# Decoder trunk on 8 cores: the samples' values in four column groups, and a batch of their own in the norm

## The chip, the cores and the metric

One Trainium2 chip, one program on its 8 cores. Each core computes one prompt of 2048 tokens and 16 of the 128 sample tokens; the cores exchange nothing. The metric is the device time of the slowest core, in microseconds.

## The reference, cut to what matters

Four layers over a stream x. In each, `h = RMSNorm(x)*(1+scale(c)) + shift(c)` is projected by one wide matrix into the inputs of three token mixers, whose outputs are projected, gated by sigmoids of h and added to x through an output projection. The change lies in mixer B's values:

```
v = _layernorm(jax.nn.gelu(b_v), lnv_g, lnv_b)      # b_v = h @ w_in[:, values], 512 columns
y_b = _spatial_gate(u, v, sgu_w, sgu_b) * silu(b_g)
y_a = a_b * short_conv(a_c * a_h) * silu(a_g)       # mixer A, which comes right behind it here
```

A prompt's v is mixed over chunks of 128 tokens. A sample is one token, so its v is only scaled.

## The kernel before, in words

Everything but the values is kept with features on the partitions and tokens along the free axis. A layer is computed in two units, `h == 0` (tokens 0 to 1023, tiles of 512 and 512 columns) and `h == 1` (tokens 1024 to 2047 and the 16 samples, tiles of 384, 384 and 272 columns, the last with 256 tokens and the samples).

A unit's order on every engine is: values (V), mixer A for four feature groups m, mixer C for four groups g, the chunk mixing and mixer B's gates, the merge, the output projection. The program is written out per engine (`pe`, `act`, `dve`, `pool`, `sp`); the engines meet at semaphores, and the class `Plan` counts ahead of time which value of which semaphore each step has to wait for. Each engine does its list strictly in order.

**Values.** For each block of 128 tokens, `pe` (L686) makes 8 products over the 8 chunks of the contraction (`KC = 8`): the tokens are the stationary operand, the 512 weight columns stream, and the result is a bank of 128 x 512. In `h == 1` a ninth block holds the 16 samples: again 8 products of 512 streamed columns, with 16 stationary columns. `act` applies Gelu from the bank to a temporary (L937). `dve` normalizes in batches, blocks 0 to 3 and then blocks 4 to 8: statistics per block (L1250, L1251), one chain of ten small operations per batch for the inverse root (L1254, `guess`, two `newton`), one scaling per block (L1261), and for block 7 and the samples another to `v7` and `vS` (L1265).

**Mixer A.** For each m and each tile, `pe` makes four groups of 8 products (L603), in the order gate `p_ag`, `p_ah`, `p_ac`, `p_ab`. `act` takes `p_ag` (Silu, L954) and `p_ah` (a copy, L957). `dve` multiplies `p_ac` by the copy (L1291), `act` does the first tap of the convolution (L960), `dve` the other two (L1295, L1297), the product with `p_ab` (L1300) and the product with the gate (L1303).

**Banks.** PSUM has a ring of seven banks (`bank`) and one aside. The ring is handed out in program order: a group may begin when the group seven places ahead of it has been read. So with (m, tile) as a name, `p_ac(0,2)` waits for the reader of `p_ab(0,0)`, which is L1300 of tile (0,0); `p_ah(1,0)` waits for L1291 of tile (0,1); and `p_ac(1,0)` waits for L1300 of tile (0,1). The temporaries are a ring of ten, handed out in the same way.

**Mixer C.** For g = 0 to 3, `pe` makes the inputs (L603), `act` copies them, `dve` scans and subtracts (L1177, L1185), and `pe` multiplies the result by a small matrix (L628).

## Time and profile before

| | |
|---|---|
| median of 3 runs | 2746.35 us (2364.05, 2746.35, 2758.99) |
| the profiled execution | 2366.26 us |
| its span, core 3 | 2364.7 us (the 8 cores: 2355.7 to 2364.7) |
| outside the span | 1.6 us |
| mean granted TensorE clock | 0.994 on core 3, 0.994 to 0.999 on all |
| TensorE busy | 2320.6 us, 98% of the span |
| VectorE, ScalarE, GpSimd busy | 69%, 36%, 5% |

Every duration used below comes from the profiled execution, core 3. L686 is line 686 of the kernel before. PE is TensorE, PEld its weight loads, DVE VectorE, ACT ScalarE. A row of the timeline has its start and its length in us; the end of a matmul record lies about 0.17 us behind the moment at which the next one has begun, since products are pipelined, so times between starts are used for TensorE. A bracket behind a row gives the idle time before it and what ended it. The chain is the sequence of work that ended last, each piece with its start and its length.

### The profile page before, as it was taken

How to read it: one execution, taken by the hardware profiler on the slowest of the kernel's cores; microseconds unless marked ns; L12 is line 12 of the kernel's file. 1: busy time of each engine (PE TensorE's matmuls, PEld its weight loads, DVE VectorE, ACT ScalarE, POOL GpSimd, SP SyncE). 2: the span in 40 equal slices, each digit the busy share in tenths (PEclk: the TensorE clock that was granted, in tenths of full speed). 3: DMA queues.
4: the chain of work that ended last, by engine and by line, in shares of the span. 5: the costliest groups of instructions: out<-in, count | busy, mean ns of one | idle time of the engine just before them, and what ended most of it. 6: DMA issues, size and time to landing. Idle time of an engine off the chain costs nothing.

```text
span 2364.7 us, 44165 instructions; the slowest of 8 cores (2355.7 to 2364.7 us)
## 1 busy us (share of the span) xinstructions
PE 2320.6 (98%) x14324; PEld 1298.2 (55%) x14324; DVE 1625.0 (69%) x3297; ACT 856.6 (36%) x1606; POOL 115.0 (5%) x209
## 2 busy tenths in 40 slices
PE   4999999999999999999999999999999999999998
PEld 1444446666544445666654444566664444466666
DVE  4775676866767667776676667776676766778776
ACT  3433232433324324343233333343323433334335
POOL 0000000000000000000000000000000000000002
PEclk7999999999999999999999999999999999999999
DMA  8774555654455344564444536365543333545344
GB/s 182 139 158 76 99 112 98 102 94 90 85 95 90 71 85 95 96 105 86 80 90 74 105 63 118 75 93 103 95 87 75 72 72 72 106 78 73 59 104 127
DMA packets 54718, 223.50 MB, mean 95 GB/s; under 512 B 15008, under 2 KB 23072, under 8 KB 30944
## 3 DMA queue, kind: packets, MB, share of 16 engines
q0 software_dynamic: 27216, 194.52, 46.8%
q1 hardware_dynamic: 27280, 26.15, 3.8%
q8 instruction: 122, 2.00, 0.4%
q14 instruction: 100, 0.82, 0.1%
HBM read 405.14 MB, written 12.00 MB: 176 GB/s over the span
## 4 chain that ended last, share of the span: by engine, by line
PE 93%; DVE 3%; DMA 2%; issue 1%; ACT 0%; DVEq 0%; SPq 0%; ACTq 0%; POOLq 0%
PE bk L603 63%; PE bk L794 14%; PE bk L812 8%; PE bk L686 5%; DMA sb_xT<-xp 1%; PE bk L840 1%; PE side L612 1%; PE bk L628 1%; PE bk L757 1%; DMA sb_slot<-wa 0%; DVE sb_tmp L1177 0%; DVE sb_pm L1185 0%; DVE sb_xT L1200 0%; DVE sb_tmp L1407 0%; DVE sb_tmp L1078 0%
## 5 line engine op out<-in xcount | busy, mean ns | idle before, releaser
L603 PE MATMUL bk<-sb_hT,sb_slot 128*128 128x512 bf16 (+2 forms) x8960 | 1658.3, 338 | 3.5 <-DVE sb_hT L1205 1.3
L603 PEld LDWEIGHTS bk<-sb_hT,sb_slot 128*128 128x128 bf16 x8960 | 872.5, 98 | 689.5 <-issue 9.3
L1007 ACT ACTIVATE sb_tmp<-bk 128x512 f32<-128x512 f32 (+2 forms) x480 | 246.9, 514 | 696.1 <-PE bk L603 632.0
L1407 DVE SCALAR_TENSOR_TENSOR sb_tmp<-sb_tmp,bk 128x512 f32<-128x512 f32 (+2 forms) x480 | 277.6, 583 | 299.5 <-PE bk L794 259.5
L812 PE MATMUL bk<-sb_mg,sb_slot 128*128 128x512 bf16 (+2 forms) x1088 | 196.3, 343 | 0.0
L1516 POOL DMA_DIRECT2D sb_slot<-wm x160 | 85.2, 533 | 1930.4 <-PE bk L603 1429.0
L812 PEld LDWEIGHTS bk<-sb_mg,sb_slot 128*128 128x128 bf16 x1088 | 106.4, 98 | 88.7
L960 ACT ACTIVATE sb_tmp<-sb_zbuf,sb_colsT 128x512 f32<-128x512 f32 (+2 forms) x80 | 58.2, 728 | 234.0 <-DVE sb_zbuf L1291 234.0
L794 PE MATMUL bk<-sb_yA,sb_slot 128*128 128x384 bf16 (+2 forms) x640 | 137.8, 338 | 0.0
L794 PE MATMUL bk<-sb_yC,sb_slot 128*128 128x384 bf16 (+2 forms) x640 | 137.8, 338 | 0.0
L794 PE MATMUL bk<-sb_yB,sb_slot 128*128 128x384 bf16 (+2 forms) x640 | 137.8, 338 | 0.0
L873 ACT ACTIVATE sb_hT<-sb_tmp,sb_modT 128x384 bf16<-128x384 f32 (+2 forms) x144 | 87.3, 626 | 116.8 <-DVE sb_tmp L1111 116.8
L686 PE MATMUL bk<-sb_slot,sb_hT 128*128 128x512 bf16 (+1 forms) x544 | 120.2, 379 | 0.0
L1414 DVE TENSOR_TENSOR sb_mg<-sb_tmp,sb_tmp 128x512 bf16<-128x512 f32 (+2 forms) x160 | 94.3, 589 | 29.4 <-DVE sb_tmp L1407 29.4
L1414 DVE TENSOR_TENSOR sb_tmp<-sb_tmp,sb_tmp 128x512 f32<-128x512 f32 (+2 forms) x160 | 94.2, 589 | 17.4 <-DVE sb_tmp L1407 0.9
L1458 DVE SCALAR_TENSOR_TENSOR sb_xT<-bk,sb_modT,sb_xT 128x512 f32<-128x512 f32 (+2 forms) x136 | 88.9, 655 | 22.6 <-PE bk L812 21.9
L1295 DVE SCALAR_TENSOR_TENSOR sb_tmp<-sb_zbuf,sb_colsT,sb_tmp 128x512 f32<-128x512 f32 (+2 forms) x80 | 51.5, 644 | 61.5 <-ACT sb_tmp L960 61.4
L794 PEld LDWEIGHTS bk<-sb_yB,sb_slot 128*128 128x128 bf16 x640 | 62.6, 98 | 49.1
L794 PEld LDWEIGHTS bk<-sb_yA,sb_slot 128*128 128x128 bf16 x640 | 62.6, 98 | 49.1
L794 PEld LDWEIGHTS bk<-sb_yC,sb_slot 128*128 128x128 bf16 x640 | 62.6, 98 | 49.1
L686 PEld LDWEIGHTS bk<-sb_slot,sb_hT 128*128 128x128 bf16 (+1 forms) x544 | 52.6, 97 | 64.7 <-issue 2.1
L1111 DVE SCALAR_TENSOR_TENSOR sb_tmp<-sb_xT,sb_gsP,sb_rstd 128x384 f32<-128x384 f32 (+2 forms) x144 | 87.4, 626 | 0.0
(162 smaller groups left out, 1752.2 us busy)
## 6 DMA issues: line engine op xcount, KB each, us to landing
sb_slot<-wm POOLq DMA_DIRECT2D x160, 1024.0 KB, 9.1
sb_slot<-wa POOLq DMA_DIRECT2D x24, 1024.0 KB, 8.8
yp<-sb_xT SPq DMA_DIRECT2D x4, 1024.0 KB, 10.0
sb_xT<-xp SPq DMA_DIRECT2D x3, 1024.0 KB, 30.6
sb_xT<-xp SPq DMA_DIRECT2D x2, 1536.0 KB, 25.2
sb_xT<-xp SPq DMA_DIRECT2D x1, 2048.0 KB, 10.5
sb_lnv<-lnv SPq DMA_DIRECT2D x8, 256.0 KB, 9.1
yp<-sb_xT SPq DMA_DIRECT2D x4, 512.0 KB, 3.2
```

Of the source, the lines that this page charges most:

```text
L603: ins = e.matmul(bk, weights(kc), self.hT[:, kc, c0:c0 + wd], start=kc == 0, stop=kc == KC - 1)
L686: ins = e.matmul(bk[0:rows, :], self.hT[:, kc, c0:c0 + rows], w[:, kc * 512:(kc + 1) * 512], start=kc == 0, stop=kc == KC - 1)
L794: ins = e.matmul(bk[:, 0:n], block(base + 8 + k4), self.yb[br][:, k4, c0:c0 + n], start=k4 == 0, stop=k4 == 3)
L812: ins = e.matmul(bk[:, 0:n], w[:, b * 128:(b + 1) * 128], self.mg[:, kc, c0:c0 + n], start=kc == 0, stop=kc == KC - 1)
L873: e.activation(out=self.hT[:, kc, c0:c0 + n_p], in_=got("tmp", "hx", l, h, ti, kc)[:, 0:n_p], func=AF.Identity, bias=self.modT[:, l % 2, k ...
L960: e.activation(out=acc[:, 0:n_p], in_=self.zbuf[m % 2][:, 2 + c0:2 + c0 + n_p], func=AF.Identity, bias=cb, scale=w2).then_inc(S["a_cv"], 1)
L1007: e.activation(out=gt[:, 0:n], in_=got("bank", "p_gt", *k)[:, 0:n], func=AF.Tanh, scale=0.5).then_inc(S["gt"], 1)
L1111: e.scalar_tensor_tensor(out=t[:, 0:n_p], in0=self.xT[:, kc, x0:x0 + n_p], scalar=self.gsP[:, kc:kc + 1], in1=self.rstd[:, c0:c0 + n_p], o ...
L1407: e.scalar_tensor_tensor(out=gt[:, 0:n], in0=gt[:, 0:n], scalar=1.0, in1=got("bank", "p_br", *k)[:, 0:n], op0=ALU.add, op1=ALU.mult).then_ ...
L1414: e.tensor_tensor(out=o, in0=acc[:, 0:n], in1=gt[:, 0:n], op=ALU.add).then_inc(S["mg"], 1)
L1458: e.scalar_tensor_tensor(out=self.xT[:, j, x0:x0 + n_p], in0=bk[:, 0:n_p], scalar=self.modT[:, l % 2, 16 + j, 0:1], in1=self.xT[:, j, x0:x ...
L1516: e.dma_start(out=self.slots[f % NSLOT][:, :], in_=src).then_inc(self.w_in[f % NSLOT], 16)
```

## The change

Only the samples' block (block 8, `h == 1`) and the batches of the norm change; it happens once in each of the four layers.

- TensorE: the 8 products of the samples' block go to four column groups of the array by `kc % 4`, each group's results to 16 partitions of the same bank from partition 0, 32, 64 and 96 on. Each group sums two chunks of the contraction, so four partial sums ("quarters") are left in the bank.
- ScalarE: copies quarters 1, 2 and 3 to temporaries, waits for VectorE's sum, and then applies Gelu to it, now from SBUF to SBUF.
- VectorE: adds the four quarters in three additions (`samples_sum`). It does so within the norm of blocks 4 to 7, between their statistics and their chain of small operations. The first two additions are followed by a wait for their own end.
- The norm has three batches in `h == 1`: blocks 0 to 3, blocks 4 to 7, and the samples alone. The third is done after tile (0,0) of mixer A, behind L1303 and ahead of L1291 of tile (0,1).
- The bank of block 8 and the two extra temporaries are free once the sum is made; the scaled `vS` is awaited as `v_n` of batch 2.

```diff
--- before.py
+++ after.py
@@ -66,7 +66,7 @@
 
 def batches_of(h):
     b = blocks_of(h)
-    return (b[0:4], b[4:])
+    return (b[0:4], b[4:8]) + ((b[8:],) if h == 1 else ())
 
 
 def after(l, h):
@@ -261,9 +261,15 @@
             self.take("small", "v", (l, h, bi), ("v_n", l, h, bi))
             for blk, rows, c0 in batch:
                 k = (l, h, blk)
-                group("p_v", k, ("v_ge",) + k, (f,))
+                group("p_v", k, ("v_ge",) + k if blk < 8 else ("v_sum", l), (f,))
                 out = h == 1 and blk >= 7
                 self.tmp("v", k, ("v_n", l, h, bi) if out else ("vb",) + k)
+                if blk == 8:
+                    for q in (2, 3):
+                        self.tmp("v_q", (l, q), ("v_sum", l))
+                    for q in (1, 2, 3):
+                        mark("v_part", l, q)
+                    mark("v_sum", l)
                 mark("v_ge", *k)
                 if blk < 8:
                     mark("vb", *k)
@@ -683,7 +689,11 @@
                             e.wait_ge(*at("hs", l))
                     bk = bank("p_v", l, h, blk)
                     for kc in range(KC):
-                        ins = e.matmul(bk[0:rows, :], self.hT[:, kc, c0:c0 + rows], w[:, kc * 512:(kc + 1) * 512], start=kc == 0, stop=kc == KC - 1)
+                        if blk < 8:
+                            ins = e.matmul(bk[:, :], self.hT[:, kc, c0:c0 + rows], w[:, kc * 512:(kc + 1) * 512], start=kc == 0, stop=kc == KC - 1)
+                        else:
+                            q = kc % 4 * 32
+                            ins = e.matmul(bk[q:q + NS, :], self.hT[:, kc, c0:c0 + rows], w[:, kc * 512:(kc + 1) * 512], start=kc < 4, stop=kc >= 4, tile_position=(0, q))
                     ins.then_inc(S["p_v"], 1)
                     if (l, h) == (0, 0):
                         if blk == 0:
@@ -934,7 +944,15 @@
                 for blk, rows, c0 in blocks_of(h):
                     g = tile("tmp", "v", l, h, blk)
                     e.wait_ge(*at("p_v", l, h, blk))
-                    e.activation(out=g[0:rows, :], in_=got("bank", "p_v", l, h, blk)[0:rows, :], func=AF.Gelu_apprx_tanh).then_inc(S["v_ge"], 1)
+                    bk = got("bank", "p_v", l, h, blk)
+                    if blk < 8:
+                        e.activation(out=g[:, :], in_=bk[:, :], func=AF.Gelu_apprx_tanh).then_inc(S["v_ge"], 1)
+                    else:
+                        for q in (1, 2, 3):
+                            part = g if q == 1 else tile("tmp", "v_q", l, q)
+                            e.activation(out=part[0:NS, :], in_=bk[q * 32:q * 32 + NS, :], func=AF.Copy).then_inc(S["v_part"], 1)
+                        e.wait_ge(*at("v_sum", l))
+                        e.activation(out=g[0:NS, :], in_=g[0:NS, :], func=AF.Gelu_apprx_tanh).then_inc(S["v_ge"], 1)
                     if (l, h) == (0, 0):
                         k = (0, 0, blk % 4, blk // 4)
                         t = tile("tmp", "yc_b", *k)
@@ -1234,6 +1252,16 @@
         raw_gate(1, 3)
         first_h(1)
 
+        def samples_sum(l):
+
+            a = got("tmp", "v", l, 1, 8)[0:NS, :]
+            e.wait_ge(*at("v_part", l, 1))
+            step(e.tensor_tensor(out=a, in0=got("bank", "p_v", l, 1, 8)[0:NS, :], in1=a, op=ALU.add), "d_samp")
+            e.wait_ge(*at("v_part", l, 2))
+            step(e.tensor_tensor(out=a, in0=a, in1=got("tmp", "v_q", l, 2)[0:NS, :], op=ALU.add), "d_samp")
+            e.wait_ge(*at("v_part", l, 3))
+            e.tensor_tensor(out=a, in0=a, in1=got("tmp", "v_q", l, 3)[0:NS, :], op=ALU.add).then_inc(S["v_sum"], 1)
+
         for l in range(nl):
             for h in range(2):
                 tiles = TILES[h]
@@ -1241,7 +1269,7 @@
                 places = ada_places(l, h, nl)
 
 
-                for bi, batch in enumerate(batches_of(h)):
+                def norm_of(bi, batch):
                     sm = tile("small", "v", l, h, bi)
                     nb = len(batch)
                     mv = sm[:, 30:40].rearrange("p (b c) -> p b c", c=2)
@@ -1250,6 +1278,8 @@
                         step(e.bn_stats(out=sm[0:rows, 6 * i:6 * i + 6], in_=got("tmp", "v", l, h, blk)[0:rows, :]), "small")
                         ins = e.bn_aggr(out=mv[0:rows, i, :], in_=sm[0:rows, 6 * i:6 * i + 6])
                     step(ins, "small")
+                    if h == 1 and bi == 1:
+                        samples_sum(l)
                     x, y, t = sm[:, 40:40 + nb], sm[:, 45:45 + nb], sm[:, 50:50 + nb]
                     step(e.tensor_scalar(out=x, in0=mv[:, 0:nb, 1], scalar1=EPS, scalar2=None, op0=ALU.add), "small")
                     guess(x, y, t, "small")
@@ -1264,6 +1294,9 @@
                             o = self.v7 if blk == 7 else self.vS
                             e.tensor_scalar(out=o[0:rows, :], in0=g[0:rows, :], scalar1=mv[0:rows, i, 0:1], scalar2=y[0:rows, i:i + 1], op0=ALU.subtract, op1=ALU.mult)
                     e.memset(sm[0:1, 60:61], 0.0).then_inc(S["v_n"], 1)
+
+                for bi, batch in enumerate(batches_of(h)[0:2]):
+                    norm_of(bi, batch)
                     if (l, h) == (0, 0):
                         for blk, rows, c0 in batch:
                             k = (0, 0, blk % 4, blk // 4)
@@ -1301,6 +1334,8 @@
                         e.wait_ge(*at("a_ab", *k))
                         e.wait_ge(*at("a_si", *k))
                         e.tensor_tensor(out=self.yb[0][:, m, c0:c0 + n], in0=acc[:, 0:n], in1=si[:, 0:n], op=ALU.mult).then_inc(S["ya"], 1)
+                        if (h, m, ti) == (1, 0, 0):
+                            norm_of(2, batches_of(h)[2])
                     if h == 0:
                         e.tensor_copy(out=self.zcarry[:, m, :], in_=zb[:, HALF:HALF + 2]).then_inc(S["zc"], 1)
                     else:
@@ -1314,7 +1349,7 @@
                             e.wait_ge(S["mask_in"], 16)
                         e.tensor_tensor(out=self.wsT[:, :, :], in0=self.wsT[:, :, :], in1=self.mask[:, :].unsqueeze(1).broadcast_to([128, 8, 128]), op=ALU.mult).then_inc(S["wsm"], 1)
                     if h == 1 and m == 1:
-                        e.wait_ge(*at("v_n", l, 1, 1))
+                        e.wait_ge(*at("v_n", l, 1, 2))
                         e.wait_ge(S["lnv_in"], 32 * (l + 1))
                         for v, rows in ((self.v7, 128), (self.vS, NS)):
                             step(e.tensor_tensor(out=v[0:rows, :], in0=v[0:rows, :], in1=self.lnv[0:rows, 0, :], op=ALU.mult), "d_samp")
```

## Rows read from the trace of the kernel before

**Rows 1.** The page, busy time of TensorE and the chain by engine and line.

```profile
PE 2320.6 (98%) x14324; PEld 1298.2 (55%) x14324; DVE 1625.0 (69%) x3297; ACT 856.6 (36%) x1606; POOL 115.0 (5%) x209
...
PE 93%; DVE 3%; DMA 2%; issue 1%; ACT 0%; DVEq 0%; SPq 0%; ACTq 0%; POOLq 0%
```

**Rows 2.** The chain, layer 0, second half: start us, length us, what.

```profile
336.64 15.64 PE bk L686 x72
352.28 28.32 PE bk L603 x192
```

**Rows 3.** TensorE's timeline where the samples' block ends: start us, us.

```profile
351.90 0.38 PE L686 MATMUL bk<-sb_slot,sb_hT 128*16 128x512 bf16 x1
352.21 0.34 PE L603 MATMUL bk<-sb_hT,sb_slot 128*128 128x384 bf16 x1
```

**Rows 4.** TensorE's timeline, the 64-column mixing products and what follows them.

```profile
441.58 1.08 PE L757 MATMUL bk<-sb_wsT,sb_vb 128*64 128x128 bf16 x32
442.60 3.59 PE L603 MATMUL bk<-sb_hT,sb_slot 128*128 128x384 bf16 x21
```

**Rows 5.** VectorE's timeline, layer 0, second half, from the values' norm on.

```profile
353.21 0.18 DVE L1251 BATCH_NORM_AGGREGATE sb_small<-sb_small 128x2 f32<-128x6 f32 x1
353.31 0.68 DVE L1250 BATCH_NORM_STATS2 sb_small<-sb_tmp 16x6 f32<-16x512 f32 x1
354.10 0.17 DVE L1251 BATCH_NORM_AGGREGATE sb_small<-sb_small 16x2 f32<-16x6 f32 x1
354.38 0.17 DVE L1254 TENSOR_SCALAR sb_small<-sb_small 128x5 f32<-128x5 f32 x1
...
356.82 1.92 DVE L1261 TENSOR_SCALAR sb_vb<-sb_tmp,sb_small 128x512 bf16<-128x512 f32 x4
...
359.10 0.53 DVE L1265 TENSOR_SCALAR sb_vS<-sb_tmp,sb_small 16x512 f32<-16x512 f32 x1
359.56 0.15 DVE L1284 COPY sb_zbuf<-sb_zcarry 128x2 f32<-128x2 f32 x1
...
359.96 0.56 DVE L1291 TENSOR_TENSOR sb_zbuf<-bk,sb_tmp 128x384 f32<-128x384 f32 x1 [0.24 <-DVE sb_zbuf L1284]
...
362.96 0.56 DVE L1300 TENSOR_TENSOR sb_tmp<-bk,sb_tmp 128x384 f32<-128x384 f32 x1 [0.17 <-PE bk L603]
363.69 0.56 DVE L1303 TENSOR_TENSOR sb_yA<-sb_tmp,sb_tmp 128x384 bf16<-128x384 f32 x1 [0.17 <-DVE sb_tmp L1300]
364.16 0.55 DVE L1291 TENSOR_TENSOR sb_zbuf<-bk,sb_tmp 128x384 f32<-128x384 f32 x1
...
367.13 0.56 DVE L1300 TENSOR_TENSOR sb_tmp<-bk,sb_tmp 128x384 f32<-128x384 f32 x1 [0.17 <-DVE sb_tmp L1297]
```

**Rows 6.** VectorE's timeline, layer 0, first half: an operation of 512 columns that reads a bank.

```profile
121.42 0.69 DVE L1300 TENSOR_TENSOR sb_tmp<-bk,sb_tmp 128x512 f32<-128x512 f32 x1 [0.17 <-DVE sb_tmp L1297]
```

**Rows 7.** ScalarE's timeline at the end of the values, same stretch as rows 5.

```profile
352.38 0.59 ACT L937 ACTIVATE sb_tmp<-bk 16x512 f32<-16x512 f32 x1 [1.23 <-PE bk L686]
352.98 1.28 ACT L946 ACT_TABLE_LOAD   x1
```

**Rows 8.** The chain, layer 0, first half, where TensorE waited for a bank.

```profile
110.92 0.70 DVE sb_tmp L1300
...
111.75 10.52 PE bk L603 x48
```

**Rows 9.** The chain, layer 1: one group of 384 columns.

```profile
995.38 1.30 PE bk L603 x8
```

**Rows 10.** Timeline, layer 1, branch C: last pooled tile on VectorE, its reader on TensorE.

```profile
996.70 0.42 DVE L1185 SCALAR_TENSOR_TENSOR sb_pm<-sb_tmp,sb_cxb 128x256 bf16<-128x256 f32 x1
...
997.60 0.28 PE L628 MATMUL bk<-sb_pm,sb_pwb 128*128 128x272 bf16 x1
```

**Rows 11.** Stretches of core 3: us, busy us by engine, granted clock, DMA share, GB/s.

```profile
20.00:34.00 14.00, 1.57 (x3) 0.23 (x3) 3.47 (x6) 1.08 (x3) 0.00 (x0) 0.50 1.02 174
...
108.00:111.60 3.60, 3.04 (x15) 1.18 (x12) 2.29 (x4) 1.78 (x3) 0.53 (x1) 1.00 0.27 36
```

## The prediction

> **What bounds the kernel.** I read the page's busy times and chain first: TensorE is busy for 98% of the span and is 93% of the chain [rows 1]. So a microsecond in which TensorE starts its next group later is a microsecond of the whole, and one that VectorE works longer costs nothing, until TensorE has to wait for it. The samples' block is on that path: the chain runs through the 72 products of the nine value blocks into the first two m of mixer A without a gap (15.64 us, then 28.32 us) [rows 2]. So far, shortening the samples' block looks like a gain for the whole.
>
> The next view is VectorE's timeline in the same stretch, because what stands behind the samples' block on VectorE decides whether TensorE can use the time. TensorE begins mixer A at 352.21 [rows 3]. VectorE begins it (L1291, tile (0,0)) only at 359.96, as it is still in the norm [rows 5]. TensorE runs ahead of it on the seven banks. How far it is from their end is the number on which this forecast rests.
>
> **The slack of the banks.** A group of 384 columns takes 1.30 us [rows 9]. One m, eight such groups and four of 272 columns, takes 28.32 / 2 = 14.16 [rows 2], which leaves (14.16 - 10.40) / 4 = 0.94 for one of 272. From 352.21, p_ac(0,2), the eleventh group, begins at 352.21 + 8 x 1.30 + 2 x 0.94 = 364.49. It needs the bank that L1300 of tile (0,0) reads until 362.96 + 0.56 = 363.52 [rows 5]. The same rule can be seen biting once, in the first half of layer 0: L1300 ends at 110.92 + 0.70 = 111.62 and TensorE's next group starts at 111.75 [rows 8]. With those 0.13 us from the end of the read to the start of the group, the slack is 364.49 - 363.65 = 0.84 us. The next such point is p_ac(1,0) at 352.21 + 14.16 + 2 x 1.30 = 368.97, which needs the end of L1300 of tile (0,1), 367.13 + 0.56 = 367.69: slack 1.15 us. So VectorE is one microsecond away from being the bound at the start of mixer A.
>
> **Part 1, TensorE's products.** Before, the block takes eight steps of 15.64 / 72 = 0.217 us [rows 2], and from the last product's start to mixer A's first are 0.31 us in place of 0.22 [rows 3]: 0.09 more. Altogether 1.82 us. No row has four column groups at work. The nearest is the mixing, which uses two: 32 products of 128 columns take 442.60 - 441.58 = 1.02 us, 0.032 each [rows 4], where 128 columns in sequence at the rate of the values' products would take 0.217 / 4 = 0.054. That is 1.7 times as fast with two groups, of 2 at most. For four groups: two rounds of 0.217, drawn out by 2/1.7, are 0.51, and with the 0.09 it is 0.60 us. Bounds are 0.52 (all four overlap fully) and 1.82 (nothing overlaps). I take 0.60, which makes a saving of 1.2 us in each layer, or 4.9 us in all, if nothing holds TensorE back.
>
> **Part 2, ScalarE.** Three copies of 16 x 512 from the bank; the row for a Gelu of this shape has 0.59 [rows 7], which I take for a copy. The samples' products now end some 1.2 us earlier than the 352.38 at which ScalarE starts on them [rows 7], so the copies run from about 351.2 to 353.0. The first is wanted by VectorE at 353.49 (below) and the third 1.7 us later: hidden, with the statistics of block 7 as the cover. Even at the old speed of the products the first copy ends at 352.38 + 0.59 = 352.97. ScalarE then waits in order for the sum, with Gelu, the table load (1.28) [rows 7], the Silu of tile (0,0) and the copy of p_ah(0,0) queued behind. The sum is there at 355.9 (below), so these end at 355.9 + 0.6 + 1.3 + 0.5 + 0.5 = 358.8. TensorE wants the bank of p_ag(0,0) for its eighth group at about 351.0 + 7 x 1.30 = 360.1, and VectorE wants the copy at 360.9. Nothing waits, with 1.3 us to spare at the nearer.
>
> **Part 3, the sum on VectorE.** An operation that waits for an aggregate starts 354.38 - 354.10 = 0.28 us behind the aggregate's start; that of block 7 starts at 353.21, so the first addition starts at 353.49, where the samples' statistics are gone [rows 5]. An addition of 512 columns that reads a bank takes 0.69, and 0.17 passes before one that waits for it [rows 6]; 16 partitions in place of 128 don't make an operation shorter (statistics of 16 x 512 took 0.68) [rows 5]. Three additions with two waits and 0.09 of overlap at the end (L1303 to L1291: 363.69 + 0.56 against 364.16) are 3 x 0.69 + 2 x 0.17 - 0.09 = 2.32. The chain of small operations thus starts at 355.81 where it started at 354.38: +1.43. The scaling of vS, 359.56 - 359.10 = 0.46, leaves this batch [rows 5]. Mixer A starts on VectorE 1.43 - 0.46 = 0.97 us later. Bounds: 0.5 (additions at the 0.5 of a scaling) to 1.4 (0.3 for each wait).
>
> **Part 4, the samples' batch behind tile (0,0).** This is the costly part, since small operations cost by number and not by size: statistics to the first of the chain 354.38 - 353.31 = 1.07, the chain 356.82 - 354.38 = 2.44, the scaling 0.46 [rows 5]. Sum 3.97 us in each layer, all of it ahead of L1291 of tile (0,1). Of this only 1.07 + 0.46 was there before; the 2.44 are new. Nothing hides it: VectorE went from L1303 straight into the next L1291 (364.16 lies within L1303's 363.69 + 0.56) [rows 5], with the input already there. Tile (0,1) is late by 0.97 + 3.97 = 4.94 us. Bounds 3.5 and 4.5 for the part.
>
> **What TensorE does then.** L1300 of tile (0,0) ends at 363.52 + 0.97 = 364.49, so p_ac(0,2) starts at 364.62, 0.13 later than before, though TensorE was ready at 363.3: the whole saving is spent in this wait of 1.3 us. L1300 of tile (0,1) ends at 367.69 + 4.94 = 372.63, so p_ac(1,0) starts at 372.76 against 368.97: TensorE is 3.79 us late, about 2 us of it waited at p_ah(1,0). Within mixer A no later bank has less slack (the smallest I find is 1.6 us), and VectorE is now 4.94 - 3.79 = 1.15 us later against TensorE than it was. In mixer C this meets one more tight point: the last pooled tile of g = 0 is done at 996.70 + 0.42 = 997.12 and TensorE starts on it at 997.60 [rows 10], a slack of 0.48 - 0.13 = 0.35. That costs 1.15 - 0.35 = 0.80 us in layers 1 to 3. In layer 0 both engines have an extra step there (420.50 and 421.62 are the two times), the slack is 0.99 and the cost 0.16 us. Afterwards VectorE has idle time in mixer C and catches up; TensorE, at 98%, does not.
>
> **The sum.** 3 x (3.79 + 0.80) + (3.79 + 0.16) = 17.7 us. Against the profiled execution: 2366.26 + 17.7 = 2384 us, 0.7% more. The median of the three runs shown, 2746.35, lies 16% above it; the profiled execution agrees with the lowest of them, 2364.05, within 0.1%, and the forecast is for executions of this kind. A change of under 2% either way is about what a measurement of this kernel can't tell from none.
>
> **Rivals.**
>
> (A) TensorE keeps its saving (chance 0.12). VectorE's new work would have to be hidden, as 31% of its time is idle and the chain puts only 3% on it [rows 1]. Against it stand the two slacks of 0.84 and 1.15 us under 0.97 and 4.94 us of delay. If so: 2366.26 - 4.9 = 2361 us. For the products themselves, the row shows that a full-array group starts 0.13 us behind the last of 32 tiled ones or sooner (1.02 us / 32 apart and 442.60 as the next start) [rows 4], so no drain can be made out. The Trainium skill's "TensorEngine Tiling (Array Packing)", section Tiling Modes, says that a change of the tiling mode drains the engine; an estimate from that, with one pipeline latency of 0.17 at entry and at exit, would leave 0.9 us a layer and 2363 us. The same page, section Performance Considerations, warns that tiling speeds up TensorE but not the emptying of PSUM, which may become the bottleneck; that is the side on which my own forecast lies, and this trace bears it out by the norm, not by the copies.
>
> (B) The stalls bring the clock down (chance 0.03). TensorE would wait some 5 us within 10 us in each layer. On this core the clock was 0.50 in a stretch in which TensorE was busy 1.57 of 14 us [rows 11], and its mean over the execution is 0.994, where the best core has 0.999: 0.005 x 2365 = 12 us lost to that one fall. Four falls cost 48 us: 2384 + 48 = 2432 us, slower by over 2%. It decides once a wait is long enough; the 0.7 us wait at 111 us left the clock at 1.00 [rows 11], and one of 2 us is nearer to that than to 28 us of waits.
>
> (C) The four groups don't overlap, and the change doesn't do what it says (chance 0.1, within the forecast). The samples' block still takes 1.8 us, TensorE arrives at p_ac(0,2) at 364.5, and VectorE holds it until 364.6 all the same. The time is again 2384 us; only the starts of the block's products tell it apart.
>
> (D) The delay of VectorE is worth less or more than counted (chance 0.1): with the small operations overlapping better or a wait elsewhere absorbing it, 2 us a layer, 2374; with a further tight point in mixer B, 6 us a layer, 2390.
>
> **Chances.** Forecast with (C) 0.75, (A) 0.12, (D) 0.10, (B) 0.03. The bounds of parts 3 and 4 alone give 0.9 us a layer either way (2380 to 2388), and executions differ by some 5 us; with (D) the range is 2370 to 2393. It leaves out (A) and (B). Only (B) and a failure that I don't see lie beyond 2%: slower 0.03, faster 0.01, same 0.96.
>
> **What would show it.** The eight products of the samples' block start in about 0.5 us in place of 1.7. VectorE's L1291 of tile (0,1) in layer 0 starts about 5 us later than 364.16. In the waits, TensorE stands for L1300 and L1291 in `h == 1` of every layer, about 5 us a layer with the gain that is lost there, and for the pooled tile in layers 1 to 3. If TensorE shows no wait in mixer A, or the chain doesn't pass through the small operations behind tile (0,0), the forecast fails at the slack of the banks; if it stands there but the end comes less than 10 us later, it fails at part 4.

## The result, and the profile after

| | before | after |
|---|---|---|
| median of 5 runs | 2364.93 us | 2385.06 us |
| median of the counted runs (3 and 4) | 2364.05 us | 2384.94 us |
| ratio after / before, counted runs | | 1.0087, 95% interval 1.0074 to 1.0100 |
| profiled execution, span | 2364.7 us (core 3) | 2383.5 us (core 0) |
| spans of the 8 cores | 2355.7 to 2364.7 | 2377.8 to 2383.5 |

The kernel is 20 us slower, 0.9%: 20.1 us by the medians of all five, 20.9 by the counted ones. Counted, here and below, are runs in which neither die ran at a markedly lower clock (and of the trace with sixteen added operations cores 4 to 7, whose die did not), as at least one did in two of the first three of before, so the forecast of 2384 is held to 2364 and not to 2746.35. "Measured" below gives the median of the counted runs, beside that of the kernel before in the same set of runs.

The page of the kernel after, busy time of TensorE and VectorE, and the chain by engine; they answer to [rows 1]:

```profile
PE 2319.8 (97%) x14324; PEld 1294.9 (54%) x14324; DVE 1637.0 (69%) x3349; ACT 861.3 (36%) x1618; POOL 114.8 (5%) x209
...
PE 86%; DVE 8%; issue 2%; DMA 2%; ACT 1%; DVEq 0%; SPq 0%; ACTq 0%; POOLq 0%
```

TensorE's busy time is the same to 1 us, although the samples' products take 5 us less. The busy sum hides the saving: on core 0 the values of layer 0 have 15.69 us of TensorE before and 14.45 after, but mixer A behind them has 57.34 and 57.82, since each of its three waits leaves the last 0.17 us of a record bare that a next product would overlap. What moved is the chain, in which TensorE lost 7 points and VectorE gained 5. VectorE itself is busy 12 us longer, which its share (69% both times) doesn't tell.

The waits of TensorE over the whole span (engine and line, who it waited for, us in total, times, longest); lines are those of the kernel after, L1333 is the product with `p_ab` (L1300 before), L1324 the one with `p_ac` (L1291 before):

```profile
PE bk L609 <- DVE sb_tmp L1333: 14.2, 12, 1.7
PE bk L609 <- DVE sb_zbuf L1324: 7.1, 4, 1.8
```

Before, the first of these was one wait of 0.7 us [rows 8], which is still among the twelve, and the second wasn't there. Without it they are 15 waits of 20.6 us. Each is shown 0.17 us too short, as the record ahead of it ends late; with that they are 23 us, which is what mixer A has grown by in the table below, and 5.1 of it is the saving. TensorE's timeline at the samples' block and in mixer A of layer 0, which answers to [rows 3]; a bracket is the idle time ahead and what ended it:

```profile
348.46 0.61 PE L696 MATMUL bk<-sb_slot,sb_hT 128*16 128x512 bf16 x8
...
349.00 12.43 PE L609 MATMUL bk<-sb_hT,sb_slot 128*128 128x384 bf16 x80
362.76 3.31 PE L609 MATMUL bk<-sb_hT,sb_slot 128*128 128x272 bf16 x24 [1.33 <-DVE sb_tmp L1333]
367.85 1.46 PE L609 MATMUL bk<-sb_hT,sb_slot 128*128 128x384 bf16 x8 [1.78 <-DVE sb_zbuf L1324]
370.84 11.67 PE L609 MATMUL bk<-sb_hT,sb_slot 128*128 128x384 bf16 x80 [1.53 <-DVE sb_tmp L1333]
```

The eight products and the gap behind them take 349.00 - 348.46 = 0.54 us. Then ten groups run, and three waits follow at the three places p_ac(0,2), p_ah(1,0) and p_ac(1,0). VectorE in the same stretch, answering to [rows 5] (L1259 to L1263 are the three additions, L1278 to L1295 from 363.26 on the samples' own batch, L1324 tiles (0,0) and (0,1)):

```profile
351.62 0.68 DVE L1259 TENSOR_TENSOR sb_tmp<-bk,sb_tmp 16x512 f32<-16x512 f32 x1 [0.17 <-DVE sb_small L1279]
352.48 0.68 DVE L1261 TENSOR_TENSOR sb_tmp<-sb_tmp,sb_tmp 16x512 f32<-16x512 f32 x1 [0.17 <-DVE sb_tmp L1259]
353.33 0.68 DVE L1263 TENSOR_TENSOR sb_tmp<-sb_tmp,sb_tmp 16x512 f32<-16x512 f32 x1 [0.17 <-DVE sb_tmp L1261]
353.94 0.15 DVE L1284 TENSOR_SCALAR sb_small<-sb_small 128x4 f32<-128x4 f32 x1
...
359.06 0.56 DVE L1324 TENSOR_TENSOR sb_zbuf<-bk,sb_tmp 128x384 f32<-128x384 f32 x1 [0.24 <-DVE sb_zbuf L1317]
...
363.26 0.68 DVE L1278 BATCH_NORM_STATS2 sb_small<-sb_tmp 16x6 f32<-16x512 f32 x1
...
366.69 0.54 DVE L1295 TENSOR_SCALAR sb_vS<-sb_tmp,sb_small 16x512 f32<-16x512 f32 x1
367.16 0.54 DVE L1324 TENSOR_TENSOR sb_zbuf<-bk,sb_tmp 128x384 f32<-128x384 f32 x1
```

To set this beside before, both are counted from the start of the value blocks in that unit (336.47 on the core shown before, which is 352.21 less the 15.74 of the table below; 334.55 after). Tile (0,0) begins on VectorE at 23.49 before and 24.51 after (+1.02), tile (0,1) at 27.69 and 32.61 (+4.92), p_ac(1,0) on TensorE at 32.50 and 36.29 (+3.79).

The table that was of most use is this one, with five landmarks on TensorE in the second half of each layer: values, mixer A, transposes of vS (they open mixer C), mixing, merge. Each is the start of the first product of its line in the timeline of core 0, in both kernels; entries are us from one to the next, before -> after.

| layer | values | mixer A | mixer C | mixing, gates | to next | sum of differences |
|---|---|---|---|---|---|---|
| 0 | 15.74 -> 14.45 | 57.34 -> 62.46 | 32.03 -> 32.52 | 32.69 -> 33.23 | +0.0 | +4.9 |
| 1 | 15.74 -> 14.45 | 57.34 -> 63.38 | 31.23 -> 31.47 | 31.88 -> 31.88 | +0.35 | +5.3 |
| 2 | 15.73 -> 14.45 | 57.35 -> 63.14 | 31.27 -> 31.83 | 32.06 -> 31.95 | +0.0 | +5.0 |
| 3 | 15.73 -> 14.45 | 56.53 -> 62.61 | 30.43 -> 30.67 | 32.15 -> 32.68 | | +5.6 |

1.28 us are saved in each layer and 5.1 to 6.1 lost in mixer A right behind. The sum is 20.7 us, the measured difference 20.1 to 20.9. In the text below "the table" means the same quantities for another kernel; between runs of one kernel its entries agree within about 0.1 us, while the first 330 us of the span differ by up to 10, so it resolves what the medians can't.

### The profile page after: what moved, and what is told of

Read it like the earlier page. It is cut to its first block, busy times and chain, and to the rows that moved or that the text cites. A ratio compares the mean times of both kernels' runs of the same rounds, so it can differ in the third digit from the quotient of the medians.

```text
span 2383.5 us, 44305 instructions; the slowest of 8 cores (2377.8 to 2383.5 us)
## 1 busy us (share of the span) xinstructions
PE 2319.8 (97%) x14324; PEld 1294.9 (54%) x14324; DVE 1637.0 (69%) x3349; ACT 861.3 (36%) x1618; POOL 114.8 (5%) x209
## 4 chain that ended last, share of the span: by engine, by line
PE 86%; DVE 8%; issue 2%; DMA 2%; ACT 1%; DVEq 0%; SPq 0%; ACTq 0%; POOLq 0%
PE bk L609 58%; PE bk L804 14%; PE bk L822 8%; PE bk L693 3%; DMA sb_xT<-xp 1%; PE bk L850 1%; DVE sb_small L1278 1%; DVE sb_vb L1291 1%; PE side L618 1%; ACT sb_tmp L978 1%; PE bk L634 1%; DVE sb_tmp L1330 1%; DVE sb_tmp L1328 0%; DVE sb_tmp L1195 0%; DVE sb_tmp L1333 0%
## 5 line engine op out<-in xcount | busy, mean ns | idle before, releaser
L693 PE MATMUL bk<-sb_slot,sb_hT 128*128 128x512 bf16 x512 | 113.0, 379 | 0.0
L878 ACT ACTIVATE sb_tmp<-sb_xT 128x384 f32<-128x384 f32 (+2 forms) x160 | 86.2, 539 | 0.0
```

The source lines that it names most:

```text
L693: ins = e.matmul(bk[:, :], self.hT[:, kc, c0:c0 + rows], w[:, kc * 512:(kc + 1) * 512], start=kc == 0, stop=kc == KC - 1)
L878: e.activation(out=q[:, 0:n], in_=self.xT[:, kc, h * HALF + c0:h * HALF + c0 + n], func=AF.Square).then_inc(S[kind], 1)
```

## The experiments

The theory: VectorE's place in time at the start of mixer A sets TensorE's through the ring of seven banks, so both added pieces of VectorE work cost what exceeds the slack, and TensorE's saving vanishes in the wait. Rivals: the tiled products themselves cost the time; a busy microsecond of any engine counts in full; the clock falls.

**One half of the change alone: the batch.** The samples' products, their reading and the temporaries are as before.

```diff
-                            q = kc % 4 * 32
-                            ins = e.matmul(bk[q:q + NS, :], ..., start=kc < 4, stop=kc >= 4, tile_position=(0, q))
+                        ins = e.matmul(bk[0:rows, :], ..., start=kc == 0, stop=kc == KC - 1)
-                    if h == 1 and bi == 1:
-                        samples_sum(l)
```

> Only the batches of the norm are changed; the samples' products, their one reading by Gelu and the ring of temporaries are as before. Theory (VectorE sets the start of mixer A through the banks): the samples' statistics and scaling leave the norm of blocks 4 to 7, so VectorE reaches tile (0,0) 0.9 + 0.46 = 1.35 us earlier; the samples' own batch (3.97 us) puts tile (0,1) 2.6 us later than before. TensorE waits only at p_ac(1,0), by 2.6 - 1.15 = 1.5 us a layer, and in layers 1 to 3 once more at p_ac(2,2) by about 0.5. Sum 4 x 1.5 + 3 x 0.5 + some tenths in mixer C = 8 to 10 us, so 2373 to 2375. Rival (the tiled products and the switches of the array cost the time): 2365, as there are none here. Second rival (each small operation costs its full time): 4 x 2.6 = 10.5 us and the lost tail, 2377 or more.

Measured: 2374.70 us against 2365.01, ratio 1.0038 (1.0022 to 1.0054). Waits of TensorE in layer 0 and in layer 1 (L1303 is the product with `p_ab` in this kernel):

```profile
PE bk L603 <- DVE sb_tmp L1303: 1.3, 1, 1.3
...
PE bk L603 <- DVE sb_tmp L1303: 1.5, 1, 1.5
```

One long wait a layer, of the size expected, with no column group in the kernel. Mixer A is 1.5, 2.1, 1.7 and 1.9 us longer than before; by the starts of the groups in layer 1 that is 0.18 us at p_ah(1,0), 1.70 at p_ac(1,0) and 0.22 at p_ac(2,2), where about 0.5 was expected. So close to half of the loss comes from where the samples' batch stands, and the tiled products have no part in it.

**The other half alone: the products and the sum.** The samples stay in the batch of blocks 4 to 8.

```diff
-    return (b[0:4], b[4:8]) + ((b[8:],) if h == 1 else ())
+    return (b[0:4], b[4:])
+                        if blk == 8:
+                            samples_sum(l)
                         e.wait_ge(*at("v_ge", l, h, blk))
-                        if (h, m, ti) == (1, 0, 0):
-                            norm_of(2, batches_of(h)[2])
```

> The products in column groups and the sum are in, but the samples' norm stays in the batch of blocks 4 to 8, with the sum just ahead of the samples' statistics. Theory: the three additions (2.4 us) and the wait for Gelu (0.8 us), which now stands between sum and statistics, put every tile of mixer A 3.2 us later on VectorE. The slack is 0.84 and TensorE comes 1.28 us earlier, so it waits 3.6 us at p_ac(0,2) and is 2.4 us later than before; no wait at p_ac(1,0). With the rest of VectorE's lag some tenths more: 2.4 to 2.9 us a layer, 2375 to 2377. With the batch alone this would add up to more than the whole change moved, 20 us, if the two did not share the slack. Rival (the small operations behind tile (0,0) are harmless and the products or the sum are all of it): 2385.

Measured: 2381.34 us against 2365.01, ratio 1.0064 (1.0044 to 1.0084), 4 us more than the theory allowed. The waits are as it says, 1.43 + 1.91 = 3.3 us, though they fall on p_ah(0,2) and p_ac(0,2) (TensorE's timeline, core 5, layer 0, and the stretches behind it with busy times and granted clock):

```profile
363.81 1.09 PE L609 MATMUL bk<-sb_hT,sb_slot 128*128 128x272 bf16 x8 [1.43 <-DVE sb_zbuf L1324]
366.81 9.37 PE L609 MATMUL bk<-sb_hT,sb_slot 128*128 128x272 bf16 x51 [1.91 <-DVE sb_tmp L1333]
```

```profile
360.00:365.00 5.00, 3.46 (x25) 2.17 (x23) 3.84 (x10) 1.24 (x3) 0.00 (x0) 1.00 0.00 0
365.00:370.00 5.00, 3.19 (x15) 2.23 (x16) 3.53 (x7) 1.50 (x4) 0.00 (x0) 0.69 0.00 0
```

The clock is the third number from the end: 1.00, then 0.69 as a mean of a stretch in part at 2.4 GHz and in part at 1.2. On this core it fell in mixer A of layers 0, 1 and 3, which took 62.67, 62.43 and 63.14 us; where it didn't fall, on this core in layer 2 and on core 0 in layers 0, 1 and 3, mixer A took 61.03, 61.65, 61.01 and 60.55. So a fall cost 1.6, 0.8 and 2.6 us here, 5 us in all. Without the falls mixer A is 3.7 to 4.3 us longer than before, which less the saving of 1.28 is 2.4 to 3.0, about as expected. Over 8 cores and 4 layers there were 16 places with a fall in 32, the costliest of 2.9 us. So the theory of the banks held, the sum was short by the clock, and that rival, which I had as improbable, is alive beside it. The two halves lose 9.7 and 16.3 us; less the 5 us of the falls they add up to 21, which is the whole.

**Is TensorE's own time on the path?** The changed kernel with the samples' eight products three times over.

```diff
-                    for kc in range(KC):
+                    for kc in [k for _ in range(3 if blk == 8 else 1) for k in range(KC)]:
```

> The changed kernel with the samples' eight tiled products made three times over (the last time counts), 16 more products, which at the measured 8 in some 0.54 us is 0.9 to 1.1 us more of TensorE in each layer. Theory: TensorE waits for VectorE at p_ac(0,2) by 1.3 us in any case, so the added time comes out of that wait and the total stays at 2385 within 1 us; the wait falls to 0.3 us. Rival (TensorE's own time counts, 97% busy): plus 4 us, 2389.

Measured: 2384.11 us against 2384.94 for the changed kernel. The table has the values 0.86 us longer in each layer and mixer A 0.9 us shorter (62.49 -> 61.61, 63.44 -> 62.52, 63.21 -> 62.30, 62.66 -> 61.76, core 5). The waits for the product with `p_ab` in layer 0 fall from 2.9 us to

```profile
PE bk L609 <- DVE sb_tmp L1333: 2.0, 2, 1.5
```

Sixteen more products a layer are free. Within the first wait the length of the samples' block doesn't matter in the changed kernel.

**How much does VectorE have to spare?** The kernel before, with small operations of 0.27 us each added to the norm ahead of mixer A; first three of them, then eight.

```diff
+                    if h == 1 and bi == 1:
+                        for _ in range(3):      # 8 in the second kernel
+                            step(e.tensor_scalar(out=x, in0=mv[:, 0:nb, 1], scalar1=EPS, scalar2=None, op0=ALU.add), "small")
                     guess(x, y, t, "small")
```

> The kernel before with three more small operations (0.27 us each with its wait, 0.81 us) in the norm of blocks 4 to 8, ahead of mixer A, in the four layers. Theory: the delay is just under the slack of 0.84 us at p_ac(0,2), so nothing is lost there; in layers 1 to 3 the slack at p_ac(2,2) is 0.60 and 0.2 us may be lost in each. 0 to 1 us more in all. Rival (VectorE is on the path as a whole, each us counts): 4 x 0.81 = 3.2 us more, 2368.

Measured: 2366.97 us against 2364.61, ratio 1.0009 (1.0000 to 1.0019). That is 2.4 us more, above the 0 to 1 of the theory and nearer to the rival's 3.2. Mixer A grew by less than 0.1 us in layers 0 to 2 and by 0.4 in layer 3, so in three layers the slack there covers 0.81 us as read. But mixer C grew by 0.6 us in layers 1 and 2 and 0.3 in layer 3, and the mixing by 0.2 in layer 0 and 0.5 in layer 3: the delay passed mixer A unseen and came out at the next tight place.

> The same with eight small operations, 2.16 us. Theory: 2.16 - 0.84 = 1.3 us lost at p_ac(0,2) in each layer, and 0.24 more in layers 1 to 3: 5.3 to 6.5 us more, about 2371. Rival (VectorE on the path as a whole): 8.6 us more, 2373.5. Second rival (VectorE off the path, 69% busy): no difference.

Measured: 2372.99 us against 2364.61, ratio 1.0035 (1.0022 to 1.0048), which is 8.4 us more. The wait in layer 0 is the 1.3 expected, give or take a tenth (mixer A is 1.4 us longer):

```profile
PE bk L603 <- DVE sb_tmp L1303: 1.2, 1, 1.2
PE bk L603 <- DVE sb_mixed L1375: 0.7, 1, 0.7
```

The second line is one more tight place, in the mixing. Mixer A is 1.4 to 2.1 us longer, and mixer C with the mixing 0.1 to 1.1. By the medians the rival "every us counts" (8.6) did better than my 5.3 to 6.5. By the table it isn't that every microsecond counts in one place, but that there are several places with less than a microsecond each, one behind the other. A slack read at the first of them is an upper bound.

**What is the saving worth by itself?** The kernel before with the tiled products and nothing else; only the first quarter is used and the sum left out.

```diff
-                        ins = e.matmul(bk[0:rows, :], ..., start=kc == 0, stop=kc == KC - 1)
+                            q = kc % 4 * 32
+                            ins = e.matmul(bk[q:q + NS, :], ..., start=kc < 4, stop=kc >= 4, tile_position=(0, q))
```

> The kernel before with the samples' products in four column groups and nothing else; it leaves out the addition of the other three quarters and takes the first quarter as the sum, so the samples' values are incomplete. VectorE and ScalarE do what they did before. Theory: TensorE comes 1.28 us earlier to a slack of 0.84, so it waits 0.44 us at p_ac(0,2) and keeps 0.84 us a layer: 3.4 us less than before, 2361.5; less where the wait at p_ac(2,2) in layers 1 to 3 (slack 0.6 there) takes some more, down to 2.6 us less. Rival (the saving is TensorE's to keep): 5.1 us less, 2359.8. Second rival (switching the array to column groups and back drains it and eats the saving): 2365.

Measured: 2364.11 us against 2365.01, ratio 0.9996 (0.9985 to 1.0007). Not the 3.4 us less of my theory. The table: values -1.28 in each layer; mixer A +0.46, +0.80, +0.69, +0.80; mixer C 0.0, +0.26, +0.61, +0.25; mixing +0.48 in layer 0, +0.26 in layer 3. What is kept is 0.6 us in all. TensorE's waits in layer 1:

```profile
PE bk L603 <- DVE sb_tmp L1304: 0.5, 2, 0.3
```

Even with an addition that costs nothing, the column groups gain next to nothing: VectorE has not become faster, and TensorE runs up against it at two banks in mixer A and again behind. A drain on switching the array can't be the reason, since the values did get 1.28 us shorter.

**Taking the batch out of VectorE's way.** The changed kernel, with the samples' batch cut in five pieces that stand between L1324 and the wait for ScalarE's first tap, where VectorE is idle for 0.8 to 0.9 us in each tile.

```diff
+                        if h == 1 and (m, ti) in ((0, 1), (0, 2), (1, 0), (1, 1), (1, 2)):
+                            if (m, ti) == (0, 1):
+                                pieces = samples_norm()
+                            next(pieces)
                         e.wait_ge(*at("a_cv", *k))
-                        if (h, m, ti) == (1, 0, 0):
-                            norm_of(2, batches_of(h)[2])
```

> The changed kernel with the samples' own batch cut in five pieces, each put where VectorE waits for ScalarE's first tap of the convolution anyway (0.9 us in tiles of 384 and 0.8 in those of 272), in tiles (0,1) to (1,2). Gelu writes its result to vS, so that the temporary is free for mixer A. Theory: of the 3.97 us some 0.2 to 0.5 are left; with the sum's 0.97 TensorE waits 1.3 us at p_ac(0,2) as in the changed kernel, and 0 to 0.3 at p_ac(1,0). The total is 2365 to 2368. Rival (the cost is in the sum or in the products and not in where the batch stands): 2380 to 2385.

Measured: 2368.48 us against 2364.61, ratio 1.0018 (1.0008 to 1.0027): some 16 of the 20 us are gone. In layer 0 a wait of 1.4 us is left (the changed kernel had 4.6), the one that the sum makes:

```profile
PE bk L609 <- DVE sb_tmp L1357: 1.4, 1, 1.4
```

The total is 0.5 us above the range I gave; layers 1 to 3 show a second, smaller wait.

**Taking the sum off VectorE, first try: GpSimd.** As the last, with four copies by ScalarE and three additions on GpSimd, behind the DMA that refills the values' slot.

```diff
+            if freed[0:1] == ("p_v",) and freed[2] == 1:
+                for q in (1, 2, 3):
+                    e.wait_ge(*self.at("v_part", l, q))
...
+                    e.tensor_tensor(out=a, in0=a, in1=self.got("tmp", "v_q", l, q)[0:NS, :], op=ALU.add).then_inc(...)
```

> As the kernel with the five pieces, and the sum made by GpSimd from four copies of ScalarE, so that VectorE has neither the sum nor the samples' statistics ahead of mixer A and reaches it 1.35 us earlier than in the kernel before. Theory: TensorE, 1.28 us earlier too, finds the slack of 0.84 + 1.35 - 1.28 = 0.9 us and keeps the whole saving: 5.1 us less than before, 2359.8. Rival (GpSimd's additions are slow or disturb VectorE, so that Gelu, the table load and the copy of p_ah(0,0) come late): the wait comes back as one for ScalarE's copy, 2362 to 2367.

Measured: 2366.11 us against 2364.61, ratio 1.0003 (0.9993 to 1.0012). The theory, 5.1 us less, missed by over 6; the total is in the range of the rival, though the wait that came back (0.8 us in layer 0) is for the product with `p_ab` and not for ScalarE's copy. GpSimd's and VectorE's timelines in layer 0, core 5:

```profile
351.21 4.12 POOL L1577 TENSOR_TENSOR sb_tmp<-sb_tmp,sb_tmp 16x512 f32<-16x512 f32 x3 [0.38 <-ACT sb_tmp L953]
```

```profile
352.62 0.17 DVE L1086 TENSOR_SCALAR sb_small<-sb_small 128x4 int32<-128x4 int32 x1
352.89 1.05 DVE L1087 TENSOR_SCALAR sb_small<-sb_small 128x4 int32<-128x4 int32 x1
354.04 0.17 DVE L1090 TENSOR_TENSOR sb_small<-sb_small 128x4 f32<-128x4 f32 x1
354.31 1.05 DVE L1091 SCALAR_TENSOR_TENSOR sb_small<-sb_small 128x4 f32<-128x4 f32 x1
```

While GpSimd adds (1.4 us each), two of VectorE's small operations take 1.05 us in place of 0.17. The same comes in each of the four layers (once with 0.69), and nowhere outside these stretches. That is 1.76 us on the very chain that was to be shortened. The trace shows that they happen together; through what the two engines meet is not shown.

**Second try: TensorE.** The bank is copied once, as bf16, by ScalarE; a product with a matrix of 0 and 1 adds the quarters.

```diff
+                            if (h, m, ti, c) == (1, 0, 0, 0):
+                                bk = bank("p_vs", l, ring="side")
...
+                                e.wait_ge(*at("v_part", l))
+                                e.matmul(bk[0:NS, :], self.sel[:, :], self.tmpb[...][:, :], start=True, stop=True).then_inc(S["p_vs"], 1)
-                        for q in (1, 2, 3):
-                            part = g if q == 1 else tile("tmp", "v_q", l, q)
-                            e.activation(out=part[0:NS, :], in_=bk[q * 32:q * 32 + NS, :], func=AF.Copy).then_inc(S["v_part"], 1)
+                        e.activation(out=gb[:, :], in_=bk[:, :], func=AF.Copy).then_inc(S["v_part"], 1)
```

> The quarters are added by TensorE: ScalarE copies the whole bank once as bf16, and one product of 512 streamed columns with a selection matrix (behind p_ag(0,0)) leaves the sum in the side bank, from where Gelu reads it. The samples' norm stands in the five gaps. VectorE has nothing of the samples ahead of mixer A and comes to it 1.35 us earlier than in the kernel before. Theory: TensorE saves 1.28 and gives 0.22 to 0.4 for the new product, 0.9 to 1.05 us a layer; VectorE is earlier by more than that, so that no wait of mixer A or behind comes back: 3.6 to 4.2 us less than before, 2361. Rival (VectorE isn't what took the saving in the kernel with the products only, but something in mixers B and C that follows TensorE's start): 0 to 1 us less, 2364 to 2365.

Measured: 2361.20 us against 2364.41, ratio 0.9976 (0.9951 to 1.0001). The medians are 3.2 us apart; one run of before at 2390.97 pulls the ratio down and widens its interval. TensorE, layer 0, core 5:

```profile
343.04 0.61 PE L695 MATMUL bk<-sb_slot,sb_hT 128*16 128x512 bf16 x8
...
343.58 1.47 PE L608 MATMUL bk<-sb_hT,sb_slot 128*128 128x384 bf16 x8
...
344.98 0.38 PE L714 MATMUL side<-sb_tmpb,sb_sel 128*16 128x512 bf16 x1
...
345.30 11.94 PE L608 MATMUL bk<-sb_hT,sb_slot 128*128 128x384 bf16 x79
```

The product delays the next group by 345.30 - 343.58 - 1.30 = 0.42 us. The table: values 14.45 against 15.74, mixer A 57.76 against 57.34 (56.95 against 56.53 in layer 3), mixer C within 0.2 and the rest within 0.3 us of before. It is 0.87 us a layer, with no wait in mixer A.

**The same products without a sum, with VectorE relieved.** The first quarter only, as above, and the batch in the gaps.

> As the kernel with the products only (it leaves out the addition of the other three quarters), with the samples' norm in the five gaps, so that VectorE comes to mixer A 1.35 us earlier. Theory: the saving that went at the banks, 0.4 to 0.8 us a layer in mixer A and 0.2 to 0.6 behind it, is kept now: 5.1 us less than before, 2359.8, and no wait of TensorE for VectorE in mixer A. Rival (the saving goes to something that follows TensorE itself): 0 to 1 us less.

Measured: 2359.56 us against 2364.41, ratio 0.9976 (0.9964 to 0.9987), 4.9 us less by the medians. Mixer A took 57.34, 57.34, 57.34 and 56.53 us (core 5), as before to 0.01, behind values that are 1.28 us shorter. With the products alone the same saving was worth 0.6 us. The edit between the two moves only the samples' norm (Gelu writes to vS for it), so that VectorE comes to mixer A earlier. Behind mixer A only layer 3 still loses, 0.6 us. This is the experiment that settles the cause.

**The clock, without a column group.** The delay of the two kernels above, with sixteen operations.

> The kernel before with sixteen small operations (4.3 us) in the norm of blocks 4 to 7 and the samples. Theory of the banks: TensorE waits 4.3 - 2.9 = 1.4 us at p_ah(0,2) and 2.0 us more at p_ac(0,2), 3.5 us a layer, with some tenths behind it 14 to 16 us in all, about 2380, if the clock stays at 1.00. These two waits, 1.4 and 2.0 us with 1.3 us between, are like those of the kernel with the sum only (1.4 and 1.9), where the granted clock fell to 0.50 for 3.4 or 6.8 us in about half of the layers, and unlike those of the changed kernel (1.3, 1.8 and 1.5 us, spread over 8 us), where it never fell. If such a pair of waits brings it down, falls show here too, in mixer A of half of the layers or more, and add 1.7 to 3.4 us each: 2383 to 2390. If it was the column groups beside the waits, there are no falls.

Measured: 2385.25 us against 2364.41, ratio 1.0086 (1.0068 to 1.0104). TensorE's waits in layer 0 and the granted clock of the stretches around them, core 6:

```profile
356.28 1.09 PE L603 MATMUL bk<-sb_hT,sb_slot 128*128 128x272 bf16 x8 [1.40 <-DVE sb_zbuf L1294]
359.28 5.07 PE L603 MATMUL bk<-sb_hT,sb_slot 128*128 128x272 bf16 x20 [1.91 <-DVE sb_tmp L1303]
```

```profile
350.00:362.00 12.00, 8.69 (x54) 5.44 (x52) 8.45 (x24) 2.74 (x6) 0.00 (x0) 0.85 0.07 14
362.00:372.00 10.00, 10.00 (x55) 5.74 (x54) 6.70 (x15) 2.78 (x5) 0.53 (x1) 0.84 0.58 107
```

The same pair of waits brings the clock down, without any column group, though not each time: on cores 4 to 7 in 6 of 16 places, a little under the half expected. On this core mixer A took 63.88 and 64.23 us in layers 0 and 1, with a fall, against 60.97 and 61.64 on core 4 without: 2.9 and 2.6 us for a fall.

**The better version once more.**

> The kernel with the sum made by TensorE and the norm in the gaps once more, for the interval: its four layers were each 0.87 us shorter from the values to the end of mixer A than those of the kernel before. Theory: 3.5 to 4 us less, ratio 0.998 to 0.9985. If the gain seen was chance, the ratio is 0.9995 or more.

Measured: 2363.30 us against 2364.74, ratio 0.9995 (0.9960 to 1.0031). That is 1.4 us less where 3.5 to 4 were expected, and the ratio is the one I had named for chance. The times don't confirm the gain, and don't exclude it. The table of this execution is that of the first to 0.02 us from the values to the end of mixer A (14.45 and 57.77, 57.77, 57.76, 56.95). So each layer is 0.87 us shorter in the trace, twice; that the whole kernel is faster than before is likely, and not shown.

## Why the prediction was right and where it fell short

The forecast was 2384 us and a loss of 17.7 us; measured were 2385.06 (2384.94 counted) and 20.1 to 20.9. The mechanism was the one that the traces show, up to the third wait; what was missed is how VectorE's lag spends itself behind it. That the total lies within 1 us of the forecast is in part luck: the forecast set out from the profiled execution at 2366.26, 2.2 us above the counted median of before. By its steps:

- **Samples' products.** 0.60 us taken for the block, 0.54 measured; the saving is 1.28 where 1.2 was forecast. The four groups overlap better than the two of the mixing, and the rival that they don't is out.
- **ScalarE's copies.** Hidden, as said.
- **The sum.** +1.43 us at the chain of small operations forecast, 1.48 measured; tile (0,0) +0.97 and 1.02.
- **The batch behind tile (0,0).** 3.97 us forecast; the timeline has 367.16 - 363.26 = 3.90. Tile (0,1) +4.94 and 4.92.
- **TensorE at the three banks.** Waits of 1.3 us, about 2 us and the rest forecast; by the brackets 1.33, 1.78 and 1.53 us, by the starts of the groups 1.5, 1.95 and 1.7. p_ac(1,0) +3.79 and 3.79.
- **Behind that, the step that failed: "Within mixer A no later bank has less slack (the smallest I find is 1.6 us)".** It was read in layer 0 and carried to the others. In layer 1 of before, L1300 of tile (2,0) ends at 969.66 and its bank is wanted at 970.39 (mixer A's start at 928.99, 28.32 for two m, 0.80 for the modulation, eight groups of 1.30 and two of 0.94), a slack of 0.60 with the 0.13 of the hand-over, as VectorE loses 1 us more on the way there than in layer 0 (0.36 at the end of m = 0 and 0.68 at the end of m = 1). A lag of 1.15 us had to come out in part, and did, as a fourth wait at p_ac(2,2) that no step of the forecast has (TensorE, layer 1):

```profile
977.96 3.31 PE L609 MATMUL bk<-sb_hT,sb_slot 128*128 128x272 bf16 x24 [0.74 <-DVE sb_tmp L1333]
```

By the starts of the groups it is 0.9, 0.3 and 0.6 us in layers 1 to 3.
- **A pause in VectorE that the forecast didn't have.** In layers 2 and 3 the first wait is 1.69 us in place of 1.33, on all cores. VectorE stops there for 0.36 us more, in layer 2 between the first two additions and in layer 3 ahead of the scaling of blocks 0 to 3. The trace puts the wait down to VectorE's own operation just ahead and to nothing else, so the cause stays open; the 0.36 at the end of m = 0 in layer 1 of before is of the same length.
- **Mixer C.** 0.16 us in layer 0 and 0.80 in layers 1 to 3 forecast; 0.49, 0.24, 0.56 and 0.24 measured. Part of the lag had been spent in the fourth wait. Then there are 0.5 us in the mixing of layers 0 and 3 and 0.35 in the merge of layer 1 that I took for zero ("Afterwards VectorE has idle time in mixer C and catches up"), so that step failed too. Forecast per layer: 3.95 and three times 4.59. Measured: 4.9, 5.3, 5.0, 5.6. The miss of the sum is 3.0 us of 20.7: 2.7 more in mixer A (the fourth waits and the pauses), 1.0 less in mixer C, and 1.3 more behind it.
- **Rival (A), TensorE keeps its saving.** Out. It was also priced too high: the products alone gave 0.6 us by the table, not 4.9, as the slack of 0.84 that speaks against it works on the saving as much as on a delay.
- **Rival (B), the clock.** It didn't come in this kernel (no fall in mixer A on any core), so it is out here. But the mechanism exists: at two waits of 1.4 and 1.9 us with 1.1 us of products between them it came in 16 of 32 places, at three of 1.3, 1.8 and 1.5 us spread over 8 us in none of 32. I priced a fall at 12 us by the mean clock of the whole execution, though TensorE stood idle for most of that stretch (busy 1.57 of 14 us); one in mixer A costs 0.8 to 2.9. The chance of 0.03 was low for something that half of the layers of a close relative show.
- **The warning of the Trainium skill** ("TensorEngine Tiling (Array Packing)", Performance Considerations) that after the speed-up the emptying of PSUM may be the bottleneck: here the loss lay in the additions and the norm behind the emptying, and the copies were free. The drain named in its section Tiling Modes can't be seen: the block and the gap to the next full-array product are 0.54 us together, eight products in two rounds at 0.217 would be 0.43 of it, and the 0.11 left are about the 0.09 that this place had before the change.

## What to carry to other kernels

A shorter piece on the busiest engine is worth only what the ring behind it lets through: find the first group that needs a buffer back, subtract the end of its reader, and do this for every layer and every tight place in turn, since a lag that passes the first shows up at the next. Small operations with a wait each cost VectorE 0.27 us here, at one column as at five, so the chain for the 16 samples alone cost 2.4 us, as much as the one for five blocks together; put such a chain where the engine waits anyway, which here gave back 16 of 20 us. When work is split to make one engine faster, ask which engine joins the parts: the same sum cost 2.3 us on VectorE, slowed VectorE down from GpSimd, and took 0.42 us of TensorE as a product with a selection matrix.

## What the runs showed of the hardware

- Eight products of 16 stationary and 512 streamed columns in four column groups: 0.54 us to the next full-array product, against 1.82 for the same in sequence.
- Two waits of TensorE of 1.4 and 1.9 us close together brought the granted clock from 2.4 to 1.2 GHz for some us in 16 of 32 places with column groups, and in 6 of 16 without; the loss was 0.8 to 2.9 us each.
- An addition of 16 x 512 on GpSimd took 1.4 us where VectorE takes 0.68, and two of VectorE's operations of 4 columns took about 1.05 us (once 0.69) in place of 0.17 while it ran, in each of four layers.
- One, four or five columns make no difference to a small VectorE operation (0.15 to 0.17 us, 0.27 with its wait), and 16 partitions cost as much as 128 (0.68 against 0.69).
